# Second block's heads: value copies, tile order, tables and a reciprocal on the queues of ScalarE and VectorE

### Which function is being tuned?

```python
h = rms_norm(x, attn_norm)
proj = h @ w_in
aq, ak, av, iq, ik, iw, bq, bk, bv, gates = split_cols(proj)
aq = apply_rope_2(rms_norm(aq.reshape(B, S, A_HEADS, HEAD_DIM), a_q_norm), cos, sin)   # ak alike
iq = apply_rope_2(iq...);  ik = apply_rope_2(rms_norm(ik, idx_k_norm)...)
ya = sparse_attention(aq, ak, av, iq, ik, iw, k_sel)
bq = apply_rope_2(rms_norm(bq.reshape(B, S, 2 * B_HEADS, HEAD_DIM), b_q_norm), cos, sin)  # bk alike
yb = diff_attention(bq, bk, bv, lam)
g = jax.nn.sigmoid(gates + gate_bias)
merged = g_a * (ya @ w_up_a) + g_b * (yb @ w_up_b)
x = x + merged @ w_out
```

### What does the change do?

In `act_rows2`, for `bq` and `bk`, ScalarE copies the rows of tile 3 right behind those of tile 2 (and waits there for tile 3's product), ahead of tile 2's squares. For `bv` it copies all four tiles, where VectorE copied two; VectorE's two copies go. In `dve_rows2` the table of each projection moves from ahead of its weight blocks to behind the turn copies of block m = 1. The reciprocal in `RST` leaves `dve_rows2` in both layers and stands in `dve_between` at y = 2; the first gates' multiply waits for it.

```diff
--- before.py
+++ after.py
@@ -2846,12 +2846,18 @@
                     act_hi(i + 3)
                     if m == 3:
                         for t in range(4):
-                            A.wait_ge(*prod[key, t])
+                            if t < 3 or r0_ is None:
+                                A.wait_ge(*prod[key, t])
                             if r0_ is not None:
-                                act_rope(r0_ + t, ps(PB[key, t]))
+                                if t < 3:
+                                    act_rope_rows(r0_ + t, ps(PB[key, t]))
+                                if t == 2:
+                                    A.wait_ge(*prod[key, 3])
+                                    act_rope_rows(r0_ + 3, ps(PB[key, 3]))
+                                act_rope_squares(r0_ + t)
                                 if t:
                                     act_rope_root(r0_ + t - 1)
-                            elif t % 2:
+                            else:
                                 copy_a.up(A.e.activation(row_value(key, t), ps(PB[key, t]), ACT.Copy,
                                                          scale=RSTR[:, t:t + 1]), (key, t))
                         if r0_ is not None:
@@ -2866,7 +2872,6 @@
             dve_lo(J["bq", l][0] + 2 if l == 0 else 0)
             dve_rstd_rows(l)
             if l:
-                dve_rstd(summed_up(l), 512, RST)
                 dve_lo(J["bq", l][0] + 2)
             for t in range(4):
                 p = ps(PB[("idx", l), t], 324)
@@ -2883,23 +2888,19 @@
             for n in ("bq", "bk", "bv"):
                 key = (n, l)
                 r0_ = rope_no.get((key, 0))
-                dve_table(("aq" if n == "bv" else n) + str(l), RC2[:, :, :], RS2[:, :, :])
                 for m, i in enumerate(J[key]):
                     if m == 3:
-                        if l == 0 and n == "bq":
-                            dve_rstd(summed_up(l), 512, RST)
                         for t in range(4):
                             if r0_ is not None:
                                 dve_rope(r0_ + t)
                                 if t:
                                     dve_rope_end(r0_ + t - 1)
-                            elif t % 2 == 0:
-                                V.wait_ge(*prod[key, t])
-                                copy_v.up(V.e.tensor_scalar(row_value(key, t), ps(PB[key, t]), RSTR[:, t:t + 1], None, ALU.mult), (key, t))
                         if r0_ is not None:
                             dve_rope_end(r0_ + 3)
                     if m in (1, 2):
                         rope_copies(V, "v", first + rows_turned(n, m))
+                    if m == 1:
+                        dve_table(("aq" if n == "bv" else n) + str(l), RC2[:, :, :], RS2[:, :, :])
                     some(index_, index_at(n, m))
             return index_
 
@@ -3089,6 +3090,8 @@
         def dve_between(l):
             first = rope_no[("aq", l), 0]
             for y in range(UPB0 + 20):
+                if y == 2:
+                    dve_rstd(summed_up(l), 512, RST)
                 if y == 4:
                     dve_table(f"ak{l}", RC2[:, :, :], RS2[:, :, :])
                 at = each_third(y, 7)
@@ -3119,6 +3122,7 @@
                     g, j = at
                     V.wait_ge(*prod["gate", l, g, j])
                     if g == 0:
+                        V.wait_ge(*rstd[summed_up(l)])
                         V.wait_ge(*turned["rope", first + 7])
                     if g == 3:
                         V.wait_ge(*weighed["u", l, 15])
```

### Where does the old version spend its time?

How to read it: one execution, slowest core, us unless ns; L and a number is a source line. 1 busy time by engine, 2 the same in 40 slices (tenths; PEclk the granted TensorE clock), 3 DMA queues, 4 the chain that set the end, 5 groups by cost and what they waited for, 6 DMA issues and landing times.

```text
span 2336.1 us, 28105 instructions
## 1 busy us (share of the span) xinstructions
PE 2209.0 (95%) x10765; PEld 1671.9 (72%) x10765; DVE 1244.7 (53%) x2367; ACT 840.5 (36%) x1482; POOL 353.7 (15%) x273
## 2 busy tenths in 40 slices
PE   7999988779989999999999999998999999999999
PEld 4885676543436776778878888876677787888887
DVE  4743446642226867675644334468666755443442
ACT  4444442411113446433433223344554433332221
POOL 0111023000001444330000000035343200000000
PEclk9999999979999999999999999999999999999999
DMA  8216310399994221221232332232222123323322
GB/s 299 62 55 218 115 37 11 145 384 410 409 409 164 70 81 55 73 73 54 93 98 91 99 99 90 84 101 73 64 60 77 55 72 100 99 91 99 99 81 81
DMA packets 175580, 288.01 MB, mean 123 GB/s; under 512 B 13486, under 2 KB 125656, under 8 KB 175448
## 3 DMA queue, kind: packets, MB, share of 16 engines
q1 hardware_dynamic: 173152, 278.73, 34.6%
q0 software_dynamic: 1152, 4.19, 0.5%
q10 hardware_dynamic: 1144, 3.29, 0.4%
HBM read 281.98 MB, written 4.19 MB: 123 GB/s over the span
## 4 chain that ended last, share of the span: by engine, by line
PE 78%; DVE 11%; DMA 4%; ACT 3%; issue 2%; SPq 1%; POOL 0%; DVEq 0%; ACTq 0%
PE PS L677 21%; PE PS L679 20%; PE PS L678 20%; PE PS L1451 3%; PE PS L2440 3%; PE PS L1433 2%; PE PS L2479 2%; PE PS L2499 1%; PE PS L1443 1%; DVE AL L880 1%; PE PS L1618 1%; DVE AL L859 1%; SPq L3630 1%; PE PS L1100 1%; PE PS L1628 1%
## 5 line engine op out<-in xcount | busy, mean ns | idle before, releaser
L677 PE MATMUL PS<-OPH,WHI 128*128 128x512 f32 x1224 | 497.1, 406 | 14.7 <-DVE OPL L1490 5.2
L679 PE MATMUL PS<-OPH,WLO 128*128 128x512 f32 x1224 | 480.5, 393 | 0.0
L678 PE MATMUL PS<-OPL,WHI 128*128 128x512 f32 x1224 | 479.1, 391 | 0.0
L628 ACT ACTIVATE WHI<-RAW 128x1024 fp32r<-128x1024 f32 (+2 forms) x282 | 292.9, 1041 | 458.2 <-PE PS L679 449.8
L649 DVE TENSOR_TENSOR WLO<-RAW,WHI 128x1024 fp32r<-128x1024 f32 (+1 forms) x187 | 224.2, 1201 | 370.7 <-ACT WHI L628 370.6
L665 POOL TENSOR_TENSOR WLO<-RAW,WHI 128x1024 fp32r<-128x1024 f32 (+1 forms) x95 | 229.8, 2421 | 960.8 <-ACT WHI L628 954.7
L677 PEld LDWEIGHTS PS<-OPH,WHI 128*128 128x128 f32 x1224 | 231.3, 189 | 80.9 <-issue 28.2
L679 PEld LDWEIGHTS PS<-OPH,WLO 128*128 128x128 f32 x1224 | 230.9, 189 | 50.3
L678 PEld LDWEIGHTS PS<-OPL,WHI 128*128 128x128 f32 x1224 | 231.6, 189 | 43.2 <-issue 1.0
L677 PE MATMUL PS<-WHI,OPH 128*128 128x512 f32 (+2 forms) x568 | 230.5, 406 | 11.8 <-ACT AL L814 4.3
L679 PE MATMUL PS<-WHI,OPL 128*128 128x512 f32 (+2 forms) x568 | 217.3, 383 | 0.0
(11 more groups left out here) (447 smaller groups left out, 3230.9 us busy)
## 6 DMA issues: line engine op xcount, KB each, us to landing
RAW<-in_w_in_dram SPq DMA_DIRECT2D x102, 512.0 KB, 3.6
RAW<-in_w_ffn_in_dram SPq DMA_DIRECT2D x88, 512.0 KB, 3.5
RAW<-in_w_ffn_out_dram SPq DMA_DIRECT2D x40, 512.0 KB, 3.4
RAW<-in_w_mod_dram SPq DMA_DIRECT2D x36, 512.0 KB, 4.5
ONCE<-in_w_down_dram SPq DMA_DIRECT2D x35, 512.0 KB, 15.7
RX<-in_w_gate_dram SPq DMA_DIRECT2D x33, 512.0 KB, 15.6
RAW<-in_w_out_dram SPq DMA_DIRECT2D x24, 512.0 KB, 4.2
ONCE<-in_w_up_dram SPq DMA_DIRECT2D x20, 512.0 KB, 14.4
```

Of the source, the lines that this page charges most:

```text
L628: hi.up(A.e.activation(q.fhi, q.flat, ACT.Copy), ("w", q.i))
L677: T.e.matmul(o, a[0], b[0], start=first, stop=False)
L678: T.e.matmul(o, a[0], b[1], start=False, stop=False)
L679: return T.e.matmul(o, a[1], b[0], start=False, stop=last)
```

### How long did it take before?

| | |
|---|---|
| median of 3 runs | 2346.12 us (2339.89 to 2346.34) |
| profiled execution | 2337.8 us |
| its span on the core | 2336.1 us |
| TensorE busy | 2209.0 us (95%) |
| VectorE busy | 1244.7 us (53%) |
| ScalarE busy | 840.5 us (36%) |
| GpSimd busy | 353.7 us (15%) |

### What happened to the run time?

The kernel now needs 0.5% less time.

The changed kernel took 2335.39 us in the median of five runs (2328.21 to 2336.67), the kernel before 2346.12 in five beside them (2339.89 to 2346.65): a ratio of 0.995, interval 0.9936 to 0.9964. It is faster by 10.7 us; the prediction said 2331.0, 15.1 faster, with a range from 2323 to 2341. The profiled execution took 2336.3 (span 2334.6), where 2322.7 was forecast from the profiled execution of before.

The account below looks back on a forecast made before the run. TensorE, busy 95% of the span, was taken as the bound, so only its waits or low clock count. Handover 11.2, first-layer rows stage 2.3 and second 1.6 sum to 15.1 us: 2346.1 to 2331.0, range 2323 to 2341.

Parts of the forecast that it names:

- Handover: Rows stage to attention's first scores: 3.7 us less waiting plus 1.9 of low clock, 5.6 a layer, 11.2 for both.
- an idle shorter than 1.9 leaves the clock alone: Handover: an idle of some 0.7 us lies well under the 1.9 that left the clock alone, so 1.9 us won.
- What is late next: Behind the handover: second turn copy ends at 836.3, VectorE ready for first softmax at 838.3; hidden, no cost.
- The reciprocal's new place: Behind attention's first softmax: costs 0, with 2.1 us of cover left; without cover up to 3.35 a layer lost.
- The reciprocal's old place: Ahead of the first `bq` reduction: leaving it gains 0.7 us in the first layer, 0 in the second.
- Turns and tables: Rows stage, turn copies ahead of tables: chain starts 0.6 us earlier, table behind the copies gives 1.0 more, each layer.
- The third rival: Slower: GpSimd holds tables ahead of second turn copies at `bq` and `bk`; 7.2 us slower, 2353.3; chance 0.04.
- Rows ahead: Tile 3's row copy earlier: waits of 2.4 and 1.9 us vanish there, but TensorE then waits at index scores.
- The rival that each wait counts in full: All of it: the chain has slack, every listed wait goes; 19.6 us gained, 2326.5; chance 0.09.
- the rival that the rows stage gives nothing: Handover only: the rows stage keeps its time, its rotations begin no earlier; 11.2 us gained, 2334.9; chance 0.18.
- Sum and median: Whole kernel: 15.1 us gained on the profiled execution, carried over unchanged to the median, 2346.1 to 2331.0.

Follow-up runs that it names:

- tables alone: Kernel before with only the tables moved behind the turn copies; mark to second unit 93.83 and 96.74 us, against 96.71 and 100.93 before.
- rows ahead alone: Kernel before with only tile 3's row copy moved ahead of tile 2's squares; mark to second unit 96.54 and 100.98 us, against 96.71 and 100.93.
- reciprocal alone: Kernel before with only the reciprocal moved to y = 2 of `dve_between`; mark to second unit 96.12 and 100.99 us, against 96.71 and 100.93.
- tile 0 on VectorE: Changed kernel with value tile 0 copied by VectorE again; mark to second unit 89.51 and 94.38 us, against 88.88 and 94.38.
- the last comparison: Kernel before (2345.2 us) beside the unedited changed kernel (2333.69, ratio 0.9949) and the changed kernel with index steps run inside the `bq` loop (2329.61, ratio 0.9924).

### Why was the prediction right, and where its sizes were off?

**Handover, 5.6 a layer: right in the first, 5.0 in the second.** From the end of the last value product to the second unit it was 11.11 before (835.42 to 846.53) and is 5.50 after (846.05 to 851.55): 5.61. In the second layer 10.48 became 5.50: 4.98. A unit at full clock with nothing in the way takes 4.73 (tables alone, second layer, 1638.99 to 1643.72); before, the first unit took 6.82 and 6.19. So the low clock cost 2.1 and 1.5, and the waiting that went is 3.5 in both layers, for 1.9 and 3.7 in the prediction. In the first layer the two misses cancel. The mis-sized term is the clock of the second layer: I had read it in the first one only. In six handovers behind 4.3 us of idle (before, rows ahead alone, reciprocal alone) the first unit took 6.19 to 6.95, so this price ran from 1.5 to 2.2. Two stretches of before, of two us each, behind the second layer's handover:

```profile
1636.60:1638.60 2.00, 2.00 (x8) 1.49 (x8) 1.77 (x9) 0.88 (x4) 0.00 (x0) 0.50 0.63 165
1638.60:1640.60 2.00, 2.00 (x8) 1.61 (x7) 0.03 (x1) 0.00 (x0) 0.00 (x0) 0.76 0.25 97
```

In the second stretch the clock is back for a part of the two us, where the first layer has 0.52 over the whole four us. That an idle shorter than 1.9 leaves the clock alone held at the handover (0.36 in after). As a rule it fails: behind an idle of 0.88 us ahead of the index scores the clock fell with tile 0 on VectorE, and behind 0.90 at the same place in the changed kernel it did not.

**What is late next: nothing, as forecast.** The second turn copy, counted from the last product's end, was due to end 0.9 behind it and ended 0.7 behind (846.73); the softmax was due 2.9 behind and came 2.6 behind (848.61).

**The reciprocal's new place: no cost, as forecast; its cover was under-read** (2.1 worked out, 3.2 measured), on the safe side. The third unit comes 4.7 us behind the second with the reciprocal there and without it.

**The reciprocal's old place: over-read in the first layer.** The prediction took 0.7; the runs give 0.5 as far as the index scores and 0.1 at the last value product, since TensorE then waits longer for GpSimd's low half. In the second layer it was nothing, as forecast.

**Turns and tables: 0.6 + 1.0 a layer.** The second layer gave 1.56 for both terms together, alone, and 1.57 in the changed kernel. In the first they gave 1.16 alone, with the clock low in the stage as before. The whole rows stage gave 2.22 there, for 2.3 forecast, and that is in part luck: the clock fell in it before (behind the wait of 2.43) and not in after. With tile 0 on VectorE it fell too, and the stage gained 85.60 - 84.00 = 1.6. So 0.6 of clock, which the prediction counted at nothing, stands where it had put 0.7 for the reciprocal. They can't be had apart by one edit, so the split of turns and tables into 0.6 and 1.0 stays argued. That the second pair of copies would come little earlier, because GpSimd holds the table in its new place too, is what the trace of after shows, answering to the earlier trace rows; first VectorE, then GpSimd:

```profile
779.28 0.61 DVE L917 COPY AL<-PS 128x128 f32<-128x128 f32 x2
779.81 2.29 DVE L792 TENSOR_TENSOR AL<-RC,RB 128x256 f32<-128x256 f32 x1
782.02 0.48 DVE L794 TENSOR_TENSOR AL<-RS,RB 128x128 f32<-128x128 f32 x2
782.43 0.61 DVE L917 COPY AL<-PS 128x128 f32<-128x128 f32 x2
```

```profile
779.44 2.37 POOL L665 TENSOR_TENSOR WLO<-RAW,WHI 128x1024 fp32r<-128x1024 f32 x1 [3.04 <-DVE AL L890]
```

The table's first instruction lasts 2.29 instead of 0.41 and ends 0.3 behind GpSimd's; the copies behind it come at 782.43, that is 769.6 on before's time, forecast 769.8. TensorE pays 0.8 for it, at line 2735, in the first layer; the second layer's list has no such wait. By the Trainium skill ("SBUF — State Buffer", Who interferes with whom) the port pair that VectorE and GpSimd share is an exclusive lock, and the order of issue decides which of the two blocks; the 2.29 beside 2.37 agree. The third rival built on this: two subtractions in a row at each of the four places. They came singly (the table's first instruction took 2.13 to 2.32 at the four places), and it stayed at 0.8.

**Rows ahead: the wait goes, the sum does not move.** So said the prediction. Alone the edit gained 0.3 to the last value product in the first layer, of 2.4 of wait and 1.7 of slow clock by the prediction's count, since TensorE then only arrives earlier at the index scores; in the second it gained nothing of 1.9. The rival that each wait counts in full falls with this run; the rival that the rows stage gives nothing falls with the tables' run (1.16 and 1.56 to the last value product).

**Sum and median.** Stages: 14.4 for 15.1; of the 0.7, 0.6 is the second layer's handover, and in the rows stages the misses cancel to 0.1. The step that missed most is the last one, carrying the gain over to medians: these differ by 10.7 and 11.5. What is between is the untouched first part. If the rest of each run took what it took in its profiled execution, the 12 runs of before in the last comparison leave 749.1 to 764.7 for the first part (mean 757.4), the 7 of the changed kernel 756.8 to 763.2 (mean 759.9). Those 2.5 turn 14.4 into 11.9, an estimate, since the clock can differ inside the stages too. Whether they are chance or belong to the changed program no run here settles: other edits of the same later stage had 751.7 and 764.0. Since each interval holds 14.4 us (0.9939), the medians don't contradict the stages.

### What carries over to other kernels?

When TensorE waits for a buffer, look at what stands ahead of the releasing instruction on its engine, and move that instruction to the engine that is idle when the product is there: the copy of tile 2 was worth 3.3 us a layer here, that of tile 0 nothing at the handover. A wait that ends in the middle of a chain is only a place to stand: count what the chain gains, not the waits that vanish, and then start the chain earlier. Where an untouched part varies by more than the edit is worth, cut the trace at a mark and compare stretches, and look at the granted clock inside them: 0.6 us of it passed here for the price of an instruction.

### What did the hardware show that I had not expected?

The same idle time can end at either clock. With the tables alone TensorE idled 3.11 us ahead of the first layer's scores and 3.13 ahead of the second's, behind the same work, and the four us from behind the first scores of each layer read

```profile
846.20:850.20 4.00, 4.00 (x13) 3.19 (x12) 1.46 (x8) 0.88 (x4) 0.46 (x1) 0.63 0.43 132
1639.40:1643.40 4.00, 4.00 (x19) 3.30 (x18) 1.64 (x8) 0.88 (x4) 0.64 (x1) 1.00 0.43 131
```

that is 0.63 and 1.00, and 1.55 us between the two units' lengths (6.28 and 4.73). One layer's clock is no price for the other's. And with nothing changed in it, the first part of the program took between 749.8 and 764.0 us in the 13 profiled executions, at a granted clock of 0.96 to 0.93 over its first 460 us. They come from more than one chip, but on one chip alone the 12 runs of the kernel before took 2337.13 to 2352.3.
